# Small loads on another queue, the input in four pieces, and the first recurrence tile ahead of part of the row products

## The chip, the cores and the metric

The kernel is written for one Trainium2 chip and runs on 8 of its cores at once. The metric is the device time in microseconds (us) of the slowest core, as the median of several runs. No core waits for another: each computes its own 64 tokens and what those need, and the cores meet only in the memory that they read.

## What is computed

The reference is one hybrid block over 512 tokens of width 1024. Cut to what matters here:

```
xn   = rmsnorm(x) ;  proj = xn @ w_in + b_in            -> lru_x, lru_g, q, k, v, g_lru, g_attn
y_lru = RG-LRU(conv(lru_x)) * gelu(lru_g)               (a recurrence over all tokens)
y_attn = attention(q, k, v) over a window of 128 tokens
h    = x + (sig(g_lru) * (y_lru @ w_o_lru) + sig(g_attn) * (y_attn @ w_o_attn)) @ w_out
out  = h + PEER(rmsnorm(h))     (8 heads choose 16 of 16384 experts each; two rows gathered for each)
```

## The kernel before, in words

Each core owns 64 tokens. The recurrence needs all earlier tokens, so the column `lru_x` is computed by every core for 512 places (its own tokens last, zeros ahead), in eight tiles of 128 channels. All other columns are computed for the own tokens, or for the nearest 128.

The recurrence tiles use a split product: weight and input are each cut into an upper part (rounded to fp32r) and the rest. `x_hi[k] = round(x[k] * gain)` is made by ScalarE (L472), `x_lo[k]` by VectorE (L699), for the eight blocks k of 128 channels. The weight slab `("lru", 0)` becomes `w_hi` on ScalarE (L461, `upper`) and `w_lo` on VectorE (L687, `lower`). One tile is 24 matmuls of 128x128 by 128x512 into one PSUM bank: for each k one with `x_hi` and one with `x_lo`, and eight with `w_lo`. `first_tile` (L1161) takes block by block what has arrived, into bank 0; `lru_tile` (L1175) does the other tiles, into bank `m % 2`.

Weights come in 512 KB slabs, in the order of `SLAB_ORDER` (L59), all issued by SyncE (SP) at L398 into a ring of 17 slots. A slot is freed when TensorE has used its slab (`slab_used`), or, for a recurrence slab, when VectorE has split it (`w_lo_ready`). Nine slabs (`EARLY`) go into memory of the recurrence and wait for the last recurrence tile (`lru_done`, L388). SP therefore carries, in order: four small loads (L375 to L378), slab 0, the eight loads of `x_t` into `ib` (L401, 256 KB each, one semaphore each), slab 1, `mat`, and all other slabs.

Biases and gains lie in memory as two rows (`row_pair`, two partitions of 2688 numbers) and are spread over 128 partitions by **row products** on TensorE (L1225 to L1228): six fp32 matmuls with the two-partition operand `pair_eye`, five of 512 columns and one of 128, into banks 2 to 7, and one more (L1229) of seven columns for the mask `carried`, into bank 0. ScalarE copies them out (`spread_rows`, L449 to L454, and L467). They need the three loads counted by `row_loaded`. `vec`, the fourth small load, holds the per-channel columns; `lam` is computed from it at once (L661, L448).

TensorE's order is written out by hand: a matmul of zeros (L1223), the wait for `row_loaded` (L1224), all row products, `first_tile`, `lru_tile(1)`, then, behind waits for `row_spread` and `ss_ready` (the sum of squares), the token statistics (L1236 to L1240) and the `kv` slabs (L1217). ScalarE's order: `exp` for `lam`, two row copies, `upper(0)`, the other row copies, the eight `x_hi`, the eight squares (L474), then the square root of the statistics (L476). VectorE: `lower(0)`, the eight `x_lo`, the split of slab 1 (L704, L687), the sum of squares (L709 to L712), `near_ready` (L716).

After the recurrence tiles come the output products (L1322), the query slabs `pq0` to `pq3` (L1383), the key scores, the choice of experts (VectorE, up to L1013), and the gather of 256 rows of `u` and `v` by GpSimd (L437), with a dot product (L1101) and a weighted sum (L1426) for each.

Of the kernel before, what the change touches and what calls it, by code (L numbers as in the profile page):

```python
# [21 lines left out]
ACT = mybir.ActivationFunctionType  # L22
X = mybir.AxisListType.X

CORES = 8
P = 128
T = 512
D = 1024
KB = D // P
# [4 lines left out]
HALF = D // 2  # L34
# [59 lines left out]
def columns(widths):  # L94
    at, first = 0, {}
    for name, width in widths:
        first[name] = at
        at += width
    return first, at
# [4 lines left out]
ROW, N_ROW = columns([("kv", 512), ("q", 512), ("lru_g", 512), ("g_lru", 512), ("g_attn", 512),  # L104
                      ("g_q", 64), ("g_k", 64)])
# [4 lines left out]
EYE, N_HALVES = (ROUNDS - 1) * QDIM, N_LATE + (ROUNDS - 1) * QDIM + P  # L110
# [20 lines left out]
def released(i):  # L131

    name, n = RING_SLABS[i]
    return ("split", n + 1) if name == "lru" else ("used", FOLDED_ORDER.index((name, n)) + 1)


def build(nc, x_t, x_own, real, slabs, gates_w, sub_keys, vecs, rows, mats, lates, late_halves,
          u_emb, v_emb, out):
    with ExitStack() as ctx:
        def sb(name, shape, dt=F32, scope=ctx):  # L140
            return scope.enter_context(nc.sbuf_tensor(name, shape, dt))

        def sem(name):
            return ctx.enter_context(nc.semaphore(name))

        bank = [ctx.enter_context(nc.psum_tensor(f"bank{i}", [P, 512], F32)) for i in range(8)]


        vec = sb("vec", [P, N_VEC])
# [4 lines left out]
        carried = sb("carried", [P, CORES - 1])  # L154
# [14 lines left out]
        ib = sb("ib", [P, KB, T], F32, front)  # L169
# [48 lines left out]
        row_pair, pair_eye = pairs[0:2, 0:N_ROW], pairs[0:2, N_ROW:N_ROW + P]  # L218
        real_pair = pairs[0:2, N_ROW + P:N_ROW + P + T]
# [36 lines left out]
        def col(name, m=0):  # L256
            return vec[:, VEC[name] + m:VEC[name] + m + 1]
# [7 lines left out]
        def matof(name, n):  # L265
# [5 lines left out]


        STAT, INV_RMS, OUT_BANK = 5, 4, 1
        ROW_BANK, ROW_CHUNKS, REAL_BANK, REAL_AT = 2, (N_ROW + HALF - 1) // HALF, 0, 0


        early_ready = [sem(f"early_ready{i}") for i in range(len(EARLY))]
# [3 lines left out]
        second_hi_ready = sem("second_hi_ready")  # L281
        w_hi_ready, w_lo_ready, x_hi_ready, x_lo_ready = (
            sem("w_hi_ready"), sem("w_lo_ready"), sem("x_hi_ready"), sem("x_lo_ready"))
        x_loaded = [sem(f"x_loaded{k}") for k in range(KB)]
        vec_loaded, mat_loaded, row_loaded = sem("vec_loaded"), sem("mat_loaded"), sem("row_loaded")
        row_mm, row_spread = sem("row_mm"), sem("row_spread")
        gw_loaded, h1_loaded = sem("gw_loaded"), sem("h1_loaded")
# [40 lines left out]
        def upper_ready(m):  # L328

            return (second_hi_ready, 1) if m == 1 else (w_hi_ready, max(m, 1))  # L330

        def square_of(k):

            return xc[:, k, :] if k < PLACES else rb[:, k - PLACES, :]
# [18 lines left out]
        def place(key):  # L353

            return early[EARLY.index(key)] if key in EARLY else ring[:, RING_SLABS.index(key) % RING, :]

        def loaded(key):

            if key in EARLY:
                return early_ready[EARLY.index(key)], 16  # L360
            turn, n = divmod(RING_SLABS.index(key), RING)
            return slab_ready[n], 16 * (turn + 1)
# [9 lines left out]

        @block.sync
        def _(sp):
            sp.dma_start(row_pair, rows.rearrange("(h t) n -> h t n", h=2)[:, 0, :]).then_inc(row_loaded, 16)  # L375
            sp.dma_start(pair_eye, late_halves[:, EYE:EYE + P]).then_inc(row_loaded, 16)
            sp.dma_start(real_pair, real[0:2, :]).then_inc(row_loaded, 16)
            sp.dma_start(vec[:], vecs).then_inc(vec_loaded, 16)  # L378
            for i, key in enumerate(SLAB_ORDER):
                if i == SLAB["pq0", 0]:  # L380

                    sp.wait_ge(gated, KB)
                    sp.wait_ge(square_ready, KB)
                    sp.dma_start(h1[:], x_own).then_inc(h1_loaded, 16)
                    sp.dma_start(keys[:], sub_keys).then_inc(keys_loaded, 16)
                if key in EARLY:

                    sp.wait_ge(lru_done, KB - 1 if EARLY.index(key) == 0 else KB)  # L388
                    if EARLY.index(key) == 0:
                        sp.dma_start(bias_rows, late_halves).then_inc(halves_loaded, 16)  # L390
                    elif EARLY.index(key) == 1:
                        sp.dma_start(gain_rows, lates.rearrange("(h t) n -> h t n", h=2)[:, 0, :])\
                            .then_inc(halves_loaded, 16)
                elif RING_SLABS.index(key) >= RING:

                    what, n = released(RING_SLABS.index(key) - RING)
                    sp.wait_ge(w_lo_ready if what == "split" else slab_used, n)
                sp.dma_start(place(key), slabs[i]).then_inc(loaded(key)[0], 16)  # L398
                if i == 0:
                    for k in range(KB):  # L400
                        sp.dma_start(ib[:, k, :], x_t[:, k, :]).then_inc(x_loaded[k], 16)  # L401
                if i == 1:
                    sp.dma_start(mat[:], mats).then_inc(mat_loaded, 16)
                if i == SLAB["lru", 2]:
                    sp.dma_start(gw[:], gates_w).then_inc(gw_loaded, 16)
            sp.wait_ge(out_ready, 1)
            sp.dma_start(out, hn[:]).then_inc(out_stored, 16)
            sp.wait_ge(out_stored, 16)
# [35 lines left out]
        def _(act):  # L444
            step = Steps(act, act_step)
            a = nc.scalar.activation
            act.wait_ge(lam_e, 1)
            a(lam[:, 1, :], lam[:, 0, :], ACT.Exp).then_inc(lam_e, 1)  # L448
            def spread_rows(chunks):  # L449

                for c in chunks:
                    n = min(HALF, N_ROW - HALF * c)
                    act.wait_ge(row_mm, c + 1)
                    a(row[:, HALF * c:HALF * c + n], bank[ROW_BANK + c][:, 0:n], ACT.Copy).then_inc(row_spread, 1)  # L454

            def upper(m):
                act.wait_ge(*loaded(("lru", m)))
                if m >= 2:

                    act.wait_ge(lru_done, m - 1)  # L460
                a(w_hi[:, m % 2, :], place(("lru", m)), ACT.Copy).then_inc(w_hi_ready, 1)  # L461

            spread_rows(range(2))
            upper(0)
            spread_rows(range(2, ROW_CHUNKS))
            act.wait_ge(row_mm, ROW_CHUNKS + 1)
            a(carried[:], bank[REAL_BANK][:, REAL_AT:REAL_AT + CORES - 1], ACT.Copy).then_inc(row_spread, 1)  # L467

            act.wait_ge(vec_loaded, 16)
            for k in range(KB):  # L470
                act.wait_ge(x_loaded[k], 16)
                a(x_hi[:, k, :], ib[:, k, :], ACT.Copy, scale=col("g_mix", k)).then_inc(x_hi_ready, 1)  # L472
            for k in range(KB):
                a(square_of(k), ib[:, k, :], ACT.Square).then_inc(sq_act, 1)  # L474
            act.wait_ge(ms_ready, 1)
            a(tok_rms[:], tok_rms[:], ACT.Sqrt).then_inc(rms_ready, 1)  # L476
            act.wait_ge(spread_rms, 1)
# [667 lines left out]
        def _(pe):  # L1145
            mm = nc.tensor.matmul
# [14 lines left out]
            def first_tile():  # L1161

                pe.wait_ge(*upper_ready(0))
                for k in range(KB):
                    for x_part, ready in ((x_hi, x_hi_ready), (x_lo, x_lo_ready)):
                        pe.wait_ge(ready, k + 1)
                        mm(bank[0][:], w_hi[:, 0, cols_of(k)], x_part[:, k, :], start=(k == 0 and x_part is x_hi),  # L1167
                           stop=False)
                    if k >= KB // 2:
                        pe.wait_ge(w_lo_ready, 1)  # L1170
                        for n in (2 * k - KB, 2 * k - KB + 1):
                            last = mm(bank[0][:], w_lo[:, 0, cols_of(n)], x_hi[:, n, :], start=False, stop=(n == KB - 1))
                last.then_inc(lru_done, 1)
# [48 lines left out]
            pe.wait_ge(consts_ready, 1)  # L1222
            mm(bank[7][:], zeros[:, 0:P], zeros, start=True, stop=True)  # L1223
            pe.wait_ge(row_loaded, 48)  # L1224
            for c in range(ROW_CHUNKS):  # L1225
                n = min(HALF, N_ROW - HALF * c)
                mm(bank[ROW_BANK + c][:, 0:n], pair_eye, row_pair[:, HALF * c:HALF * c + n], start=True, stop=True)\  # L1227
                    .then_inc(row_mm, 1)  # L1228
            mm(bank[REAL_BANK][:, REAL_AT:REAL_AT + CORES - 1], pair_eye, real_pair[:, OWN - 1:T - 1:OWN],  # L1229
               start=True, stop=True).then_inc(row_mm, 1)  # L1230
            first_tile()
            lru_tile(1)
            pe.wait_ge(row_spread, ROW_CHUNKS + 1)
            pe.wait_ge(ss_ready, 1)
# [11 lines left out]
            for b in range(4):  # L1246
                last = mm(bank[INV_RMS][:, P * b:P * (b + 1)], tok_rms[:, b:b + 1].to_broadcast([P, P]), ident,
                          start=True, stop=True)
# [26 lines left out]
            for h in range(2):  # L1275
                for j in range(4):
                    for odd in range(2):
# [3 lines left out]
                                  start=True, stop=True)  # L1281
# [13 lines left out]
            for g in range(N_KV):  # L1295
                h, j = g // 2, 2 * (g % 2)
# [277 lines left out]
```

## Time and profile before

| what | value |
|---|---|
| median of 3 runs | 386.31 us (386.21 to 387.92) |
| the profiled execution: its own time | 384.13 us |
| its span (slowest core, core 5) | 382.3 us |
| spans of the eight cores | 374.7 to 382.3 us |
| TensorE matmul busy | 257.2 us, 67% |
| VectorE busy | 223.9 us, 59% |
| ScalarE busy | 109.8 us, 29% |
| GpSimd busy | 140.3 us, 37% |
| moved by DMA | 115.85 MB, mean 303 GB/s |

The span is the time from the first to the last instruction of a core; 1.8 us of the execution lie around it. Busy time is the sum over the stretches in which an engine worked; weight loads of TensorE are kept apart from matmuls. A row of the chain of waits gives start, length and the work that ended last at each point, followed back from the end.

### The profile page before, as it was taken

What the parts mean: (1) busy time and instruction counts of PE and PEld (TensorE: products, weight loads), DVE (VectorE), ACT (ScalarE), POOL (GpSimd) and SP (SyncE); (2) the same over time, 40 slices, a digit from 0 to 9 for tenths busy, and PEclk for the clock granted to TensorE, in tenths of its full rate; (3) what the DMA queues carried; (4) which work ended last, traced back from release to release, by engine and by line L of the source; (5) the groups of instructions that cost most, each with busy time, mean ns of one, the idle gap of its engine ahead of it and who ended that gap; (6) DMA issues with size and microseconds to landing.
All of it is one profiled execution on the core that took longest, in us unless ns stands there. A gap on an engine that the chain in (4) does not pass through costs nothing.

```text
span 382.3 us, 3682 instructions; the slowest of 8 cores (374.7 to 382.3 us)
## 1 busy us (share of the span) xinstructions
PE 257.2 (67%) x1250; PEld 119.0 (31%) x1250; DVE 223.9 (59%) x516; ACT 109.8 (29%) x176; POOL 140.3 (37%) x132
## 2 busy tenths in 40 slices
PE   8899999999999989855740830912725507309095
PEld 3584555555734556633200100200101102002031
DVE  1697588959999326545947037855078572460730
ACT  4742588696698103403110001100001100000000
POOL 0000000000000000756667457666476566675840
PEclk9999999999999888855675665765765955958779
DMA  6999999996799999999999999999999999999993
GB/s 111 341 325 336 327 324 330 332 320 192 184 313 334 328 334 333 294 335 306 337 311 304 309 270 287 299 328 317 319 308 303 330 324 331 327 305 328 304 331 145
DMA packets 32584, 115.85 MB, mean 303 GB/s; under 512 B 3626, under 2 KB 3884, under 8 KB 32434
## 3 DMA queue, kind: packets, MB, share of 16 engines
q0 software_dynamic: 18432, 67.12, 55.0%
q1 hardware_dynamic: 14132, 48.49, 40.0%
q8 instruction: 10, 0.16, 0.2%
q14 instruction: 10, 0.08, 0.1%
HBM read 115.33 MB, written 0.26 MB: 302 GB/s over the span
## 4 chain that ended last, share of the span: by engine, by line
DMA 44%; PE 33%; issue 10%; POOL 9%; DVE 2%; ACT 1%; POOLq 0%; DVEq 0%
DMA ring<-v_emb,expert 10%; PE bank L1204 9%; DMA rows_in<-u_emb,expert 9%; DMA rows_early<-u_emb,expert 7%; PE bank L1182 7%; DMA rows_early<-v_emb,expert 6%; DMA ring<-u_emb,expert 6%; DMA ring<-slabs 5%; POOL rows_in L437 4%; PE bank L1158 3%; POOL ring L437 3%; PE bank L1227 2%; PE bank L1193 2%; PE bank L1217 2%; PE bank L1167 2%
## 5 line engine op out<-in xcount | busy, mean ns | idle before, releaser
L437 POOL DMA_INDIRECT rows_in<-u_emb,expert x21 | 19.9, 947 | 159.9 <-DVE expert L1013 151.8
L1426 PE MATMUL bank<-ring,w_sel 128*64 128x512 f32 x100 | 34.3, 815 | 42.5 <-DVE w_sel L1115 38.3
L1101 DVE CUSTOM_DVE_ANT_0 ring<-ring,x_wide 128x1024 f32<-128x1024 f32 x26 | 31.9, 1225 | 46.4 <-DMA ring<-u_emb,expert 45.8
L617 ACT ACTIVATE acts<-dots 128x8 f32<-128x8 f32 x8 | 1.7, 208 | 154.9 <-DVEq L1104 154.9
L1426 PE MATMUL bank<-rows_early,w_sel 128*64 128x512 f32 x64 | 22.1, 815 | 33.7 <-DVE w_sel L1115 30.3
L1426 PE MATMUL bank<-rows_in,w_sel 128*64 128x512 f32 x76 | 23.1, 735 | 24.1 <-DVE w_sel L1115 21.5
L1101 DVE CUSTOM_DVE_ANT_0 rows_in<-rows_in,x_wide 128x1024 f32<-128x1024 f32 x21 | 25.7, 1226 | 21.2 <-DMA rows_in<-u_emb,expert 20.8
L437 POOL DMA_INDIRECT ring<-u_emb,expert x26 | 24.3, 936 | 24.0 <-DMA ring<-v_emb,expert 8.7
L437 POOL DMA_INDIRECT ring<-v_emb,expert x25 | 29.6, 1183 | 9.6 <-issue 7.2
L1204 PE MATMUL bank<-ring,xg_near 128*64 128x512 f32 x128 | 29.2, 599 | 0.0
L1426 PEld LDWEIGHTS bank<-ring,w_sel 128*64 128x64 f32 x100 | 7.3, 176 | 70.4 <-DVE w_sel L1115 42.4
L437 POOL DMA_INDIRECT rows_in<-v_emb,expert x19 | 24.3, 1278 | 11.5 <-issue 4.2
L1383 PE MATMUL bank<-ring,after_lower 128*64 128x128 f32 x256 | 21.3, 331 | 7.9 <-DMA ring<-slabs 7.9
L437 POOL DMA_INDIRECT rows_early<-v_emb,expert x16 | 20.8, 1302 | 11.2 <-DMA rows_in<-u_emb,expert 9.3
L1182 PE MATMUL bank<-x_hi,w_hi 128*128 128x512 f32 x56 | 22.5, 401 | 0.0
L1182 PE MATMUL bank<-x_lo,w_hi 128*128 128x512 f32 x56 | 21.9, 391 | 0.0
L1383 PEld LDWEIGHTS bank<-ring,after_lower 128*64 128x64 f32 x256 | 18.1, 168 | 11.4 <-DMA ring<-slabs 7.0
L1426 PEld LDWEIGHTS bank<-rows_early,w_sel 128*64 128x64 f32 x64 | 4.9, 174 | 50.1 <-DVE w_sel L1115 32.2
L752 DVE SCALAR_TENSOR_TENSOR xc<-lru_in,vec,xc 128x512 f32<-128x512 f32 x24 | 18.0, 750 | 2.4 <-ACT xc L497 1.8
L1426 PEld LDWEIGHTS bank<-rows_in,w_sel 128*64 128x64 f32 x76 | 5.3, 159 | 40.4 <-DVE w_sel L1115 23.0
L1101 DVE CUSTOM_DVE_ANT_0 rows_early<-rows_early,x_wide 128x1024 f32<-128x1024 f32 x9 | 11.0, 1226 | 7.5 <-DMA rows_early<-u_emb,expert 7.3
L1204 PEld LDWEIGHTS bank<-ring,xg_near 128*64 128x64 f32 x128 | 8.5, 136 | 20.1 <-issue 20.1
(269 smaller groups left out, 473.7 us busy)
## 6 DMA issues: line engine op xcount, KB each, us to landing
ring<-slabs SPq DMA_DIRECT2D x75, 512.0 KB, 17.0
rows_early<-slabs SPq DMA_DIRECT2D x8, 512.0 KB, 11.4
ib<-x_t SPq DMA_DIRECT2D x8, 256.0 KB, 8.0
keys<-sub_keys SPq DMA_DIRECT2D x1, 1024.0 KB, 18.6
gw<-gates_w SPq DMA_DIRECT2D x1, 512.0 KB, 16.1
rows_wide<-slabs SPq DMA_DIRECT2D x1, 512.0 KB, 8.8
ring<-u_emb,expert POOLq DMA_INDIRECT x26, 12.2
ring<-v_emb,expert POOLq DMA_INDIRECT x25, 12.5
```

The costliest lines, as they stand in the source:

```text
L437: pool.indirect_dma_start(rows_of(i), None, (u_emb, v_emb)[table], bass.IndirectOffsetOnAxis(expert[:, r, GROUPS * h2 + g:GROUPS * h2 + g ...
L752: ins = v.scalar_tensor_tensor(out=xc[:, m % PLACES, :], in0=lru_in[:, k:k + T], scalar=col("conv_w", 8 * k + m), in1=xc[:, m % PLACES, :] ...
L1101: v.tensor_tensor_reduce(slot, slot, x_wide[:], 1.0, 0.0, ALU.mult, ALU.add, dots[:, batch % 2, g:g + 1]).then_inc(dot_done, 1)
L1158: last = mm(bank[m % 2][:], w_lo[:, m % 2, cols_of(k)], x_hi[:, k, :], start=False, stop=(k == KB - 1))
L1167: mm(bank[0][:], w_hi[:, 0, cols_of(k)], x_part[:, k, :], start=(k == 0 and x_part is x_hi), stop=False)
L1182: mm(bank[m % 2][:], w_hi[:, m % 2, cols_of(k)], x_part[:, k, :], start=(k == 0 and x_part is x_hi), stop=False)
L1193: last = mm(bank[2 + g][to, :], gw[at, g, m, :], xc[at, m % PLACES, :], start=True, stop=True)
L1204: last = mm(bank[BANK[name]][OWN * h:OWN * (h + 1), :], x(k), w[:, HALF * h:HALF * (h + 1)], start=(k == 0), stop=(k == KB - 1))
L1217: last = mm(bank[BANK["kv"]][:], xg_near[:, k, :], w, start=(k == 0), stop=(k == KB - 1))
L1227: mm(bank[ROW_BANK + c][:, 0:n], pair_eye, row_pair[:, HALF * c:HALF * c + n], start=True, stop=True)\
L1383: last = mm(bank[QUERY_BANK[r % 2][p]][OWN * h:OWN * (h + 1), 0:P], hg_t[:, TURNED[4 * half_k + n], :], w[:, P * (2 * n + h):P * (2 * n + ...
L1426: last = mm(bank[OUT_BANK][OWN * h:OWN * (h + 1), :], w_sel[:, batch % 2, g, :], rows_of(i)[:, HALF * h:HALF * (h + 1)], start=(batch == 0 ...
```

## The change

The four small loads are issued by ScalarE, ahead of its first activation, with `real_pair` last. `ib` is loaded in four pieces of two blocks (512 KB) with four semaphores. On TensorE the first three row products come first, then `first_tile`, then the other three and the mask's, whose result goes to bank 7 from column 256, since bank 0 is by then the first tile's. On ScalarE `upper(0)` comes first, then the eight `x_hi` and the eight squares, then all row copies.

```diff
-        ROW_BANK, ROW_CHUNKS, REAL_BANK, REAL_AT = 2, (N_ROW + HALF - 1) // HALF, 0, 0
+        ROW_BANK, ROW_CHUNKS, REAL_BANK, REAL_AT = 2, (N_ROW + HALF - 1) // HALF, 7, HALF // 2
-        x_loaded = [sem(f"x_loaded{k}") for k in range(KB)]
+        x_loaded = [sem(f"x_loaded{k}") for k in range(KB // 2)]
         @block.sync
-            sp.dma_start(row_pair, rows.rearrange("(h t) n -> h t n", h=2)[:, 0, :]).then_inc(row_loaded, 16)
-            sp.dma_start(pair_eye, late_halves[:, EYE:EYE + P]).then_inc(row_loaded, 16)
-            sp.dma_start(real_pair, real[0:2, :]).then_inc(row_loaded, 16)
-            sp.dma_start(vec[:], vecs).then_inc(vec_loaded, 16)
                 if i == 0:
-                    for k in range(KB):
-                        sp.dma_start(ib[:, k, :], x_t[:, k, :]).then_inc(x_loaded[k], 16)
+                    for k in range(0, KB, 2):
+                        sp.dma_start(ib[:, k:k + 2, :], x_t[:, k:k + 2, :]).then_inc(x_loaded[k // 2], 16)
         @block.scalar
+            act.dma_start(row_pair, rows.rearrange("(h t) n -> h t n", h=2)[:, 0, :]).then_inc(row_loaded, 16)
+            act.dma_start(pair_eye, late_halves[:, EYE:EYE + P]).then_inc(row_loaded, 16)
+            act.dma_start(vec[:], vecs).then_inc(vec_loaded, 16)
+            act.dma_start(real_pair, real[0:2, :]).then_inc(row_loaded, 16)
             act.wait_ge(lam_e, 1)
             a(lam[:, 1, :], lam[:, 0, :], ACT.Exp).then_inc(lam_e, 1)
...
-            spread_rows(range(2))
             upper(0)
-            spread_rows(range(2, ROW_CHUNKS))
-            act.wait_ge(row_mm, ROW_CHUNKS + 1)
-            a(carried[:], bank[REAL_BANK][:, REAL_AT:REAL_AT + CORES - 1], ACT.Copy).then_inc(row_spread, 1)
-
             act.wait_ge(vec_loaded, 16)
             for k in range(KB):
-                act.wait_ge(x_loaded[k], 16)
+                act.wait_ge(x_loaded[k // 2], 16)
                 a(x_hi[:, k, :], ib[:, k, :], ACT.Copy, scale=col("g_mix", k)).then_inc(x_hi_ready, 1)
             for k in range(KB):
                 a(square_of(k), ib[:, k, :], ACT.Square).then_inc(sq_act, 1)
+            spread_rows(range(ROW_CHUNKS - 1))
+            act.wait_ge(row_mm, ROW_CHUNKS + 1)
+            spread_rows(range(ROW_CHUNKS - 1, ROW_CHUNKS))
+            a(carried[:], bank[REAL_BANK][:, REAL_AT:REAL_AT + CORES - 1], ACT.Copy).then_inc(row_spread, 1)
         @block.tensor
-            for c in range(ROW_CHUNKS):
-                n = min(HALF, N_ROW - HALF * c)
-                mm(bank[ROW_BANK + c][:, 0:n], pair_eye, row_pair[:, HALF * c:HALF * c + n], start=True, stop=True)\
-                    .then_inc(row_mm, 1)
+            def row_products(chunks):
+                for c in chunks:
+                    n = min(HALF, N_ROW - HALF * c)
+                    mm(bank[ROW_BANK + c][:, 0:n], pair_eye, row_pair[:, HALF * c:HALF * c + n],
+                       start=True, stop=True).then_inc(row_mm, 1)
+            row_products(range(3))
+            first_tile()
+            row_products(range(3, ROW_CHUNKS))
             mm(bank[REAL_BANK][:, REAL_AT:REAL_AT + CORES - 1], pair_eye, real_pair[:, OWN - 1:T - 1:OWN],
                start=True, stop=True).then_inc(row_mm, 1)
-            first_tile()
             lru_tile(1)
```

## Rows read from the trace of the kernel before

**Rows 1.** Stages of core 5: busy time of each engine, clock, DMA share, GB/s.

```profile
28.00:86.00 58.00, 58.00 (x297) 32.00 (x296) 43.08 (x105) 40.01 (x53) 0.00 (x0) 1.00 1.00 328
86.00:105.00 19.00, 19.00 (x109) 11.89 (x109) 18.36 (x31) 12.47 (x19) 0.00 (x0) 1.00 0.68 188
105.00:144.00 39.00, 37.32 (x252) 17.91 (x248) 23.94 (x43) 19.26 (x27) 0.00 (x0) 0.91 1.00 327
152.00:382.00 230.00, 109.78 (x456) 35.97 (x452) 117.95 (x288) 19.26 (x44) 140.07 (x128) 0.67 0.96 307
```

**Rows 2.** Chain of waits of core 5, 86 to 152 us: start, length, what.

```profile
100.02 1.81 PE bank L1158 x8
...
123.25 20.69 DMA ring<-slabs
...
151.79 0.18 DVE expert L1013
```

**Rows 3.** Timeline of SP's queue on core 5, 84 to 123 us.

```profile
102.16 5.91 SPq L398 DMA_DIRECT2D rows_early<-slabs  x8
108.12 7.85 SPq L398 DMA_DIRECT2D ring<-slabs  x8
```

**Rows 4.** Chain of waits of core 5, 0 to 30 us.

```profile
3.60 8.84 PE bank L1227 x10
...
13.19 0.73 ACT x_hi L472
...
14.05 4.90 PE bank L1167 x10
...
22.76 3.63 PE bank L1182 x16
26.38 1.81 PE bank L1158 x8
28.20 0.79 PE bank L1237 x8
...
29.19 1.91 PE bank L1217 x4
```

**Rows 5.** Timeline of core 5, 0 to 30 us: start, length, engine, line, operation.

```profile
0.75 0.35 SPq L375 DMA_DIRECT2D pairs<-rows  x1
...
2.24 0.43 SPq L398 DMA_DIRECT2D ring<-slabs  x1
...
7.34 0.60 ACT L454 ACTIVATE row<-bank 128x512 f32<-128x512 f32 x1 [1.11 <-PE bank L1227]
...
8.36 1.06 ACT L461 ACTIVATE w_hi<-ring 128x1024 fp32r<-128x1024 f32 x1 [0.42 <-DMA ring<-slabs]
...
12.46 0.77 ACT L454 ACTIVATE row<-bank 128x512 f32<-128x512 f32 x2 [1.11 <-PE bank L1227]
...
13.19 5.01 ACT L472 ACTIVATE x_hi<-ib,vec 128x512 fp32r<-128x512 f32 x8
...
18.11 3.21 ACT L474 ACTIVATE xc<-ib 128x512 f32<-128x512 f32 x6
...
24.75 1.42 DVE L712 TENSOR_TENSOR rb<-rb 128x512 f32<-128x512 f32 x2
```

**Rows 6.** Loads of `x_t` on core 5, by tile `ib`: first two, then last two.

```profile
L401 SPq DMA_DIRECT2D ib<-x_t x2: 424/426/429, 2.7 to 3.2; - x2
...
DMA to landing us min/median/max: 7.9/8.0/8.1
...
L401 SPq DMA_DIRECT2D ib<-x_t x2: 759/770/782, 7.9 to 8.7; - x2
...
DMA to landing us min/median/max: 7.4/7.5/7.6
```

**Rows 7.** Chain of waits of core 0, 0 to 35 us.

```profile
14.05 4.22 PE bank L1167 x10
18.27 0.46 PE bank L1172 x2
...
21.47 3.63 PE bank L1182 x16
25.10 1.81 PE bank L1158 x8
```

## The prediction, made before the changed kernel ran

> **What bounds the kernel now.** I read the stage table first. From 28 to 86 us TensorE is busy all 58.00 of 58 us and DMA is full at 328 GB/s. From 86 to 105 TensorE is still busy all 19.00 us, but the DMA share falls to 0.68. From 105 on DMA is at 1.00, and at 0.96 from 152 to the end, with TensorE busy less than half of that last stage [rows 1]. So the front is TensorE's, and the rest, some 60% of the span, is the DMA's.
>
> Next the chain of waits, for the hand-over. The last lower part of a recurrence tile ends at 101.83; the chain then runs on TensorE to 123, waits 20.69 us for slabs of the query weights, and reaches the first choice of experts at 151.79 [rows 2]. SP's timeline says why those slabs come when they do: the eight early slabs are issued at 102.16, right behind the last recurrence tile, and eight more at 108.12 [rows 3]. In the stretch before, the DMA had starved on this very wait. From there on its stream has no gap. So the end of the kernel hangs on the end of recurrence tile 7, with fixed bytes behind it, and a shift of TensorE's front should pass through one for one.
>
> Last the chain of the first 30 us. On core 5 the row products fill TensorE from 3.60 to 12.44 (ten instructions, 8.84 us), then come ScalarE's copy and its first `x_hi`, 0.73 us, and the first tile's start at 14.05. The tile ends at 22.76, the second (3.63 + 1.81) at 28.20 [rows 4]. The input is not what the tile waits for: the second block, the last of the first two loads, has landed at 3.18 + 8.1 = 11.3 [rows 6], while ScalarE makes the first `x_hi` only at 13.19, because its row copies, which wait for TensorE, stand ahead in its order [rows 5].
>
> **The change part by part.** The sum is made at one point, the end of the second recurrence tile: 28.20 on core 5, and 26.91 (25.10 + 1.81) on core 0 [rows 4, 7].
>
> *Small loads to ScalarE.* SP's first slab is issued at 2.24, behind four small loads begun at 0.75 [rows 5]: a head start of 1.49 us for slab 0 and the input. ScalarE pays as much, ahead of its table load and of `exp`; its next work was `exp` and the row copies behind the first product, so I price that at nothing; if it stalls in issuing, `upper(0)` is late next. The mask's load, now fourth, can hold the row products back: below by nothing, above by one place in the queue, about 0.4 us (1.49 over four issues). I take nothing, as the matmul of zeros holds TensorE until 3.60 anyway [rows 4]. No row shows small loads sharing the engines with a slab from another queue; between 0 and about 2 us, I take 0 since the products are not the last thing that the tile waits for, as the next part shows.
>
> *Input in four pieces.* Half as many issues on SP, with the same bytes and the same order. The first piece must bring two blocks. The second landed at 11.3; with the head start, 9.8. Bounds: 11.3, if the engines and not the issue set the landing, and about 8.5, if pieces of twice the row size get through better. The last block landed at 8.7 + 7.4 = 16.1 [rows 6]; with the head start at 14.6. The eight `x_hi` at 5.01/8 = 0.63 us apart [rows 5] then run from 9.8 to 15.9, the last two held by the last piece (14.6 + 2 x 0.63). The DMA page of the Trainium skill (DMA: Bandwidth & Descriptors, "Issuing engines are not separate DMA queues") says that starting transfers on several engines saves only the sequencer's issue time. It speaks against any gain in bandwidth, and by it the head start is the most that this part gives; it is the first rival below.
>
> *First tile ahead.* Copies of the row products start at 7.34 and, three products later, at 12.46 [rows 5], so a product takes 1.71 us, and the third is done at 7.34 + 1.71 = 9.05. The tile starts at the later of this and the first `x_hi`: on core 5, 9.8 + 0.73 + 0.14 = 10.7 (0.14 is the step before 14.05). The tile took 8.71 us on core 5 and 7.42 on core 0 [rows 4, 7], because TensorE began it at the lower clock of 1.2 GHz (ten matmuls in 4.90 and 4.22 us) and rose to 2.4 on the way (16 in 3.63). The rise came 4 to 6 us after the tile began, not during 9 us of row products. I take 8.1, the middle: end 18.8.
>
> *Moved products.* Three products and the mask's cost 13.19 - 9.05 = 4.1 us at the lower clock. Behind the tile they meet the upper one: an fp32 product of 512 columns took 1.91/2 = 0.96 us [rows 4]. Two of these, a quarter for the one of 128 columns, and 0.2 for the mask's (eight one-column ones took 0.79) make 2.3: end 21.1. Bounds 2.3 and 4.1.
>
> *Second tile:* 5.44 us, end 26.5. Gain on core 5: 28.20 - 26.5 = **1.7 us**. On core 0, should the products and not the input be the floor: 9.05 + 0.14 = 9.2, and 9.2 + 8.1 + 2.3 + 5.44 = 25.0, gain 1.9. With the early landing core 5 too starts at 9.2 and gains 3.2.
>
> *Late copies on ScalarE.* TensorE waits for all row copies before the statistics. Their new place is behind the `x_hi` and eight squares. Squares took 3.21 for six, so 4.3 for eight; five copies at 0.60 and 0.5 for the rest make 3.5: done at 15.9 + 4.3 + 3.5 = 23.7, or 25.2 with the last block at 16.1. TensorE asks at 26.5. Hidden, with 1.3 us to spare at worst. The square root's table load then falls behind the copies, still ahead of the statistics. VectorE's sum of squares ended at 26.17, two us ahead of its use [rows 5]; it starts behind the `x_lo` and moves with them, so it is the next thing late once the gain passes 3 us.
>
> **Sum.** Core 5 gives 1.7, core 0 1.9, the early landing 3.2; I take 2.1. The profiled execution took 384.13, hence 382.0; the median is 2.2 above it, hence **384.2 us**. Over the bounds the gain is 0.9 to 3.4, or 382.9 to 385.4. A measurement of this kernel can tell about 0.5%, 1.9 us, from no change, so the forecast lies on that border.
>
> **The rivals.**
> *The input lands no earlier.* If startup and not SP's issue sets the landing, the first piece is in at 11.3 and the tile starts at 12.2: end of tile two at 28.0, gain 0.2, **386.1 us**. For it: the first pair took 8 us from issue to landing, on an idle SP [rows 6]. Against: slab and input were queued behind four loads. Chance 0.17.
> *The shift is lost downstream.* TensorE arrives early, but the slabs come at the DMA's pace, or the last stage ends by what the memory gives. For it: DMA is at 1.00 also from 28 to 86 [rows 1]. Against: TensorE never waited there, and DMA starved afterwards. Gain 0 to 1, **385.8 us**. Chance 0.13.
> *The clock falls again* (slower). The row products are what TensorE did for 9 us at 1.2 GHz without a rise [rows 4]. Put behind the tile, three of them could let the clock fall; then they cost 4.1, not 2.3, and the second tile starts at the lower clock. A rise 4 to 6 us into it costs half of that, 2 to 3. Total 1.8 + 2.5 = 4.3 against 2.1 gained: 2.2 us slower, **388.5 us**. It decides once the clock's loss passes 2.1; against it, one-column products between the tile and the `kv` slabs left the clock up [rows 4]. The Trainium skill (TensorE: Matmul & The Clock Gate, Part 1) makes the half rate the default that activity releases. That TensorE stayed low under gapless row products is all in this trace that bears the rival out. Chance 0.08.
> The remaining 0.62 is the forecast. That the change does not do what it says I leave out: all four places are plain reorderings.
>
> **How the numbers follow.** Of the forecast's 0.62, some 0.46 lies above 1.9 us of gain; with a little from a faster landing, faster is 0.48. The rest of it with the first two rivals is 0.44 for the same, and 0.08 slower. The range takes the forecast's bounds, 382.9 widened by 0.4 for the spread of the runs, and reaches to the first two rivals with the same spread: 382.5 to 386.6.
>
> **What would show it.** Right: in the chain, row products end near 9.1, the first tile starts between 9.2 and 10.7, the moved products follow it at 0.96 us each, tile two ends near 26.5, and tile 7 and the early slabs stand about 2 us ahead of 101.8 and 102.2. First piece landed near 9.8. Wrong: a first tile at 12, moved products at 1.7 us each, a wait for the row copies ahead of the statistics, or a tile 7 that is early and an end that is not.

## The result and the profile after

The change made the kernel slower: 390.17 us (389.72 to 390.5, 4 runs) against 386.26, ratio 1.0108 with a 95% interval of 1.0083 to 1.0132. The forecast was 384.2, in a range of 382.5 to 386.6. In the profiled execution of the changed kernel the cores span 382.8 to 388.3 us. Core 5, whose rows stand ahead of the prediction, spans 385.0.

The chain of waits of core 5 in the changed kernel, 0 to 40 us (start, length, what; it answers to [rows 4]):

```profile
1.98 8.19 DMA pairs<-real
10.16 0.04 issue
10.21 5.48 PE bank L1228 x6
15.69 4.47 PE bank L1166 x10
...
23.37 2.13 PE bank L1228 x6
25.50 0.12 PE bank L1234 x2
25.63 5.46 PE bank L1181 x16
31.08 1.81 PE bank L1157 x8
32.89 0.79 PE bank L1241 x8
```

The second tile ends at 32.89, against 28.20 [rows 4]: 4.7 us later. The rows give the parts. The first tile starts at 15.69 instead of 14.05 (+1.6). It takes 7.7 instead of 8.7 (-1.0). The moved products add 2.25. The second tile's first 16 matmuls take 5.46 instead of 3.63 (+1.8). What holds the front is the first line: the mask's load, 4 KB, the fourth and last of the small ones, issued at 1.98, lands 8.19 us later. TensorE waits for it, so three row products that used to start at 3.60 start at 10.21. Over the eight cores they start at 8.0 to 11.1 us instead of 3.5, and the first tile follows at once behind them on every core.

The timeline of the same core shows who else waits:

```profile
1.56 0.39 ACTq L445 DMA_DIRECT2D vec<-vecs  x1
1.98 0.68 ACTq L446 DMA_DIRECT2D pairs<-real  x1
...
10.16 0.21 ACT L448 ACTIVATE lam<-lam 128x8 f32<-128x8 f32 x1 [6.19 <-DVE lam L661]
10.27 1.04 ACT L461 ACTIVATE w_hi<-ring 128x1024 fp32r<-128x1024 f32 x1
...
11.22 4.99 ACT L467 ACTIVATE x_hi<-ib,vec 128x512 fp32r<-128x512 f32 x8
...
25.32 0.77 ACT L454 ACTIVATE row<-bank 128x512 f32<-128x512 f32 x2 [0.26 <-PE bank L1228]
```

`exp` stands first in ScalarE's order and needs `vec`. So `upper(0)` and all `x_hi` wait for `vec` too, and start at 10.27 and 11.22. This second delay is hidden here: the first `x_hi` is there some 4 us before the row products end at 15.69. The landing of `vec` before, then in the changed kernel, then of the first input piece, by tile:

```profile
L378 SPq DMA_DIRECT2D vec<-vecs x1: 360/360/360, 1.8 to 1.8; - x1
...
DMA to landing us min/median/max: 2.1/2.1/2.1
...
L445 ACTq DMA_DIRECT2D vec<-vecs x1: 388/388/388, 1.6 to 1.6; - x1
...
DMA to landing us min/median/max: 8.2/8.2/8.2
...
L397 SPq DMA_DIRECT2D ib<-x_t x1: 418/418/418, 1.2 to 1.2; - x1
...
DMA to landing us min/median/max: 6.6/6.6/6.6
```

The input piece was in at 1.2 + 6.6 = 7.8 us, `vec` at 1.56 + 8.2 = 9.8. The piece of 512 KB, issued 0.4 us before the 65 KB of `vec`, was in 2 us before it. The DMA view by queue shows where the small loads were. q1 is SyncE's queue, q10 ScalarE's; the columns are packets, MB and share of the engines' time, in the windows 0 to 4, 4 to 6 and 6 to 8 us:

```profile
q1 hardware_dynamic: 134, 0.52, 38.4%
q10 hardware_dynamic: 3, 0.02, 3.9%
...
q1 hardware_dynamic: 120, 0.44, 87.4%
q10 hardware_dynamic: 17, 0.01, 3.9%
...
q1 hardware_dynamic: 91, 0.32, 62.8%
q10 hardware_dynamic: 119, 0.06, 20.3%
```

In the first 4 us three packets of the small loads (0.02 MB) move beside 134 of slab and input (0.52 MB), and 119 of them, nearly all of `vec`, only between 6 and 8 us. The engines were not full in that time: both queues together held them for 42%, 91% and 83% of the three windows. Across the eight cores `vec` lands 6.4 to 9.1 us after its issue, against 1.9 to 2.4 before.

Downstream the shift runs on. SP's timeline, which answers to [rows 3]:

```profile
106.86 5.43 SPq L394 DMA_DIRECT2D rows_early<-slabs  x8
112.33 10.25 SPq L394 DMA_DIRECT2D ring<-slabs  x8
```

The early slabs go out at 106.86 instead of 102.16, again 4.7 us later. The end of the core moves less: its span grows from 382.3 to 385.0 us, by 2.7.

### The profile page after: what moved, and what is told of

It is laid out like the page before. It is cut to its first block, busy times and chain, and to the rows that moved or that the text cites. A ratio compares the mean times of both kernels' runs of the same rounds, so it can differ in the third digit from the quotient of the medians.

```text
span 388.3 us, 3679 instructions; the slowest of 8 cores (382.8 to 388.3 us)
## 1 busy us (share of the span) xinstructions
PE 246.4 (63%) x1250; PEld 115.9 (30%) x1250; DVE 223.4 (58%) x516; ACT 109.3 (28%) x176; POOL 138.7 (36%) x132
## 4 chain that ended last, share of the span: by engine, by line
DMA 45%; PE 18%; issue 12%; DVE 11%; POOL 9%; ACT 4%; ACTq 0%; SPq 0%; POOLq 0%; DVEq 0%
DMA ring<-v_emb,expert 9%; DMA rows_in<-v_emb,expert 7%; DMA ring<-u_emb,expert 7%; DMA rows_early<-u_emb,expert 6%; DMA ring<-slabs 5%; DMA rows_in<-u_emb,expert 5%; POOL rows_in L433 4%; PE bank L1181 3%; DMA rows_wide<-u_emb,expert 3%; POOL ring L433 2%; POOL rows_early L433 2%; PE bank L1430 2%; DMA pairs<-real 2%; PE bank L1228 2%; PE bank L1203 2%
## 5 line engine op out<-in xcount | busy, mean ns | idle before, releaser
L1430 PE MATMUL bank<-ring,w_sel 128*64 128x512 f32 x100 | 29.5, 709 | 49.2 <-DVE w_sel L1114 43.0
L1100 DVE CUSTOM_DVE_ANT_0 ring<-ring,x_wide 128x1024 f32<-128x1024 f32 x26 | 31.9, 1225 | 49.5 <-DMA ring<-u_emb,expert 36.0
L1430 PE MATMUL bank<-rows_in,w_sel 128*64 128x512 f32 x76 | 24.4, 784 | 27.3 <-DVE w_sel L1114 22.4
L1430 PE MATMUL bank<-rows_early,w_sel 128*64 128x512 f32 x64 | 20.2, 754 | 29.8 <-DVE w_sel L1114 27.7
L433 POOL DMA_INDIRECT ring<-v_emb,expert x25 | 31.2, 1248 | 12.2 <-issue 5.4
L433 POOL DMA_INDIRECT rows_in<-v_emb,expert x19 | 22.4, 1181 | 13.3 <-issue 5.9
L1387 PE MATMUL bank<-ring,after_lower 128*64 128x128 f32 x256 | 19.7, 303 | 7.9 <-issue 5.6
L433 POOL DMA_INDIRECT rows_early<-v_emb,expert x16 | 20.0, 1252 | 10.6 <-DMA rows_in<-u_emb,expert 7.4
L1181 PE MATMUL bank<-x_hi,w_hi 128*128 128x512 f32 x56 | 23.5, 420 | 0.0
L1181 PE MATMUL bank<-x_lo,w_hi 128*128 128x512 f32 x56 | 22.9, 408 | 0.0
L1387 PEld LDWEIGHTS bank<-ring,after_lower 128*64 128x64 f32 x256 | 16.5, 152 | 11.1 <-issue 10.7
## 6 DMA issues: line engine op xcount, KB each, us to landing
rows_early<-slabs SPq DMA_DIRECT2D x8, 512.0 KB, 12.3
```

The costliest lines, as they stand in the source:

```text
L433: pool.indirect_dma_start(rows_of(i), None, (u_emb, v_emb)[table], bass.IndirectOffsetOnAxis(expert[:, r, GROUPS * h2 + g:GROUPS * h2 + g ...
L1100: v.tensor_tensor_reduce(slot, slot, x_wide[:], 1.0, 0.0, ALU.mult, ALU.add, dots[:, batch % 2, g:g + 1]).then_inc(dot_done, 1)
L1181: mm(bank[m % 2][:], w_hi[:, m % 2, cols_of(k)], x_part[:, k, :], start=(k == 0 and x_part is x_hi), stop=False)
L1387: last = mm(bank[QUERY_BANK[r % 2][p]][OWN * h:OWN * (h + 1), 0:P], hg_t[:, TURNED[4 * half_k + n], :], w[:, P * (2 * n + h):P * (2 * n + ...
L1430: last = mm(bank[OUT_BANK][OWN * h:OWN * (h + 1), :], w_sel[:, batch % 2, g, :], rows_of(i)[:, HALF * h:HALF * (h + 1)], start=(batch == 0 ...
```

## The experiments

Times are ratios to the kernel before, run on the same chip in the same session; its own median was 384.75, 380.80 and 380.93 us in the three sessions. "Tile two" is the end of the second recurrence tile, the median over the eight cores of the profiled execution: 27.5 us before, 32.3 in the changed kernel. A core's clock "fell" when its second tile took markedly longer than at the upper clock.

### One part undone, or one part alone

`loads_on_sp`: the changed kernel with the small loads back on SyncE.

```diff
 @block.sync
+            sp.dma_start(row_pair, ...); sp.dma_start(pair_eye, ...); sp.dma_start(real_pair, ...); sp.dma_start(vec[:], vecs)
 @block.scalar
-            act.dma_start(row_pair, ...); act.dma_start(pair_eye, ...); act.dma_start(vec[:], vecs); act.dma_start(real_pair, ...)
```

> The changed kernel with one part undone: the four small loads are issued by SyncE again, ahead of the first slab. Theory (starved loads): beside the slab and the input on the other queue the small loads landed at 7 to 11 us, and held the row products and the first tile. With them back, the row products start at 3.6 us as before the change and the first tile starts at 11 to 12 us instead of 13.5 to 16.6. The clock still falls in the second tile (5.46 us instead of 3.63 for its first 16 matmuls), so the total is 385.5 to 387 us, level with the kernel before. Rival (only the clock costs): if the late loads lie beside other work, the total stays at 389 to 390.

Measured: 0.9991 (0.9975 to 1.0008), tile two at 28.5. The first tile starts at 9.97 to 12.15 us. This one edit takes back the whole loss. The chain of core 4, where the clock fell all the same:

```profile
19.41 2.13 PE bank L1228 x6
21.54 0.12 PE bank L1234 x2
21.66 5.46 PE bank L1181 x16
27.12 1.83 PE bank L1157 x8
```

It fell in three cores of eight (5.46), and in the five others those 16 matmuls took 3.85.

`only_loads_on_act`: the kernel before with the small loads on ScalarE and nothing else.

```diff
 @block.sync
-            (the four small loads)
 @block.scalar
+            act.dma_start(row_pair, ...); act.dma_start(pair_eye, ...); act.dma_start(vec[:], vecs); act.dma_start(real_pair, ...)
             act.wait_ge(lam_e, 1)
```

> The kernel before with one part of the change alone: the four small loads issued by ScalarE. Theory (starved loads): row products start at 9 to 11 us instead of 3.6; all of them stand ahead of the first tile, so the whole delay reaches it: first tile near 19 to 21 us, total 391 to 393 us. Rival (queue does not matter): the row products start within 0.5 us of 3.6 and the total is 386.

Measured: 1.0107 (1.0088 to 1.0126), tile two at 31.9; the clock fell in no core. Alone it costs as much as the whole change. The chain of core 2:

```profile
1.99 7.73 DMA pairs<-real
9.72 0.04 issue
9.76 8.91 PE bank L1227 x10
...
20.29 4.90 PE bank L1167 x10
```

The row products start at 6.7 to 9.8 us over the cores, somewhat less late than expected, and the total, 388.9 us, stays below the expected 391 to 393.

`only_four_pieces`: the kernel before with the input in four pieces.

```diff
-                    for k in range(KB):
-                        sp.dma_start(ib[:, k, :], x_t[:, k, :]).then_inc(x_loaded[k], 16)
+                    for k in range(0, KB, 2):
+                        sp.dma_start(ib[:, k:k + 2, :], x_t[:, k:k + 2, :]).then_inc(x_loaded[k // 2], 16)
```

> The kernel before with the input loaded in four pieces instead of eight. The first x_hi is made at 13.2 us, when the second pair of blocks has long landed, so both theories expect no change: 386.3 within 0.7 us. What it tells is the landing: first piece at 11.3 us on the slow cores if the bytes set it, earlier if larger rows get through better; in that case slab 1 and later slabs land earlier too.

Measured: 0.9991 (0.9974 to 1.0008), tile two at 27.5. No change, as both theories had it. The first piece is in at 8.2 to 11.7 us over the cores, median 9.7. In the changed kernel, where it is issued 1.5 us earlier, it is in at 6.9 to 9.6, median 8.2: the head start reached the landing.

`only_order`: the kernel before with the orders on TensorE and ScalarE alone.

```diff
-            (all row products and the mask's)
+            row_products(range(3))
             first_tile()
+            row_products(range(3, ROW_CHUNKS))
+            (the mask's)
             lru_tile(1)
... (ScalarE's order as in the changed kernel)
```

> The kernel before with the order alone changed: three row products, first tile, the other products, and the row copies behind the squares on ScalarE; loads on SyncE, eight pieces. Theory (the clock falls under the moved products): first tile starts at 11 to 12 us, two to three us earlier, the moved products cost 2.25 us, the second tile 7.3 instead of 5.4 us; total 385.5 to 387. Rival (the clock fell because the tile started late, not because of the products): second tile 5.4 us, total 384 to 385.

Measured: 1.0021 (0.9997 to 1.0045), tile two at 28.1. The interval includes no change. The first tile starts at 9.1 to 12.3 us instead of 14.05, but the moved products follow it and the clock fell in five cores. The order alone gave nothing. By the prediction's own sum it was worth 0.2 us where the input is in only at 11.3, and 1.9 where the products are the floor.

### Is it the queue or the company?

`loads_first`: the changed kernel, but SyncE waits for the small loads before the first slab.

```diff
+                if i == 0:
+                    sp.wait_ge(row_loaded, 48)
+                    sp.wait_ge(vec_loaded, 16)
                 sp.dma_start(place(key), slabs[i]).then_inc(loaded(key)[0], 16)
```

> The changed kernel, small loads still issued by ScalarE, but SyncE waits until they have landed before it issues the first slab. Theory (the small loads starve beside the slab and input on the other queue): alone they land 2 us after issue, row products start at 3.6 to 4.2 us, the first slab is issued at 4 and the input lands 1.5 to 2 us later than with everything on SyncE: first tile at 13 to 14 us, total 1.5 to 2 us above the kernel with its loads on SyncE, 1 to 1.5 us above before, well under the changed kernel (ratio to before 1.003 to 1.005 instead of 1.011). Rival (ScalarE's queue itself is slow for such loads): they land at 7 us or later even so, first tile past 16 us, ratio 1.01 or more.

Measured: 1.0038 (1.0012 to 1.0065), tile two at 29.5. The timeline of core 0:

```profile
1.97 0.30 ACTq L449 DMA_DIRECT2D pairs<-real  x1
3.45 0.38 SPq L397 DMA_DIRECT2D ring<-slabs  x1
...
3.53 5.49 PE L1231 MATMUL bank<-pairs 2*128 2x512 f32 x6
```

Issued by ScalarE as before, but with nothing beside them, the small loads are in by 3.45, and `vec` lands 1.8 to 1.9 us after its issue in all eight cores. So ScalarE's queue is not slow; what delayed them was the company of the 2.5 MB that SyncE issued at the same time. Whether they met at the DMA engines or on the way there is not shown. The first slab then goes out at 3.45 to 3.71 us on seven cores and at 4.79 on core 5, against 2.24 [rows 5], which this variant pays.

### The clock behind the moved products

`products_between`: from `loads_on_sp`, the products behind the first tile set one by one between the matmuls of the second. Here `lru_tile(1, {k: product})` makes the product behind the two matmuls of block k.

```diff
             row_products(range(3))
             first_tile()
-            row_products(range(3, ROW_CHUNKS))
-            (the mask's)
-            lru_tile(1)
+            lru_tile(1, {1: lambda: row_products([3]), 3: lambda: row_products([4]), 5: lambda: row_products([5]),
+                         6: mask_product})
```

> Loads on SyncE, four pieces, first tile ahead, but the three moved products and the mask's are set one by one between the matmuls of the second tile instead of in one block ahead of it. Theory (the clock falls because a stretch of nothing but two-partition products stands behind the first tile): the clock stays at 2.4 GHz in all eight cores; second tile with products takes 7.6 to 7.8 us from the first tile's end instead of 7.9 to 9.5; 0.5 to 1 us faster than with the block (ratio to before 0.996 to 0.998). Rival (the clock falls anyway, by the time since the rise): falls in as many cores as before, no gain.

Measured: 1.0051 (1.0026 to 1.0076), tile two at 31.1. The theory behind it is refuted: the clock fell in five cores of eight, and for longer. From the end of the first tile to that of the second it takes 12.1 to 12.2 us in these, and 9.1 to 9.2 in the three others, against 7.9 for the block in cores that kept the clock. TensorE's timeline of core 0:

```profile
20.27 0.39 PE L1181 MATMUL bank<-x_hi,w_hi 128*128 128x512 f32 x1
...
21.27 1.12 PE L1230 MATMUL bank<-pairs 2*128 2x512 f32 x2
22.32 0.50 PE L1181 MATMUL bank<-x_hi,w_hi 128*128 128x512 f32 x1
...
23.45 1.12 PE L1230 MATMUL bank<-pairs 2*128 2x512 f32 x2
24.50 0.80 PE L1181 MATMUL bank<-x_hi,w_hi 128*128 128x512 f32 x1
25.09 0.63 PE L1181 MATMUL bank<-x_lo,w_hi 128*128 128x512 f32 x1
```

Up to 24 us a full matmul follows the one before in 0.23 us, afterwards in 0.43. On this core the fall comes behind the second long product, with four full matmuls between the two.

`products_twice`: from `loads_on_sp`, products 3 to 5 made twice.

```diff
             first_tile()
+            for c in range(3, ROW_CHUNKS): mm(bank[ROW_BANK + c][:, 0:n], pair_eye, row_pair[...], start=True, stop=True)
             row_products(range(3, ROW_CHUNKS))
```

> Loads on SyncE, four pieces, first tile ahead, and the row products 3 to 5 made twice behind the first tile (the same result written twice). Theory (clock): 2.1 us more of the products, and the clock falls in all eight cores instead of about half, costing 1.6 us and more in each: 3 to 4 us slower than with the block made once (ratio to before 1.007 to 1.01). Rival (the fall has nothing to do with the products): only their own 2.1 us come on top, and as many cores as before keep the clock, ratio 1.004 to 1.005.

Measured: 1.0101 (1.0072 to 1.013), tile two at 31.6. The clock fell in all eight cores; in four of them even the second set of products ran at the lower clock (2.5 to 3.2 us instead of 1.94).

`four_ahead_between` and `four_ahead_block`: a fourth product ahead of the first tile, and the rest set between, or in one block.

```diff
-            row_products(range(3))
+            row_products(range(4))
             first_tile()
-            row_products(range(3, ROW_CHUNKS))
+            row_products(range(4, ROW_CHUNKS))
... (the block version; in the other, in place of the last line)
+            lru_tile(1, {1: lambda: row_products([4]), 4: lambda: row_products([5]), 6: mask_product})
```

> As the one before, with four row products ahead of the first tile. The fourth ends at 10.8 us, while the first tile waits for the input until 10 to 13 us in all but one core, so it is free there and 0.96 us come off behind the tile: 0.5 to 1 us faster than with three ahead, ratio to before 0.994 to 0.997. Rival: the products and not the input hold the tile; then it starts at 11 us in all cores and nothing is gained.

> Loads on SyncE, four pieces, four row products ahead of the first tile, the fifth, the sixth and the mask's in one block behind it. Theory (what counts is how many two-partition products TensorE meets behind the tile, not whether they stand in one block): with one long product fewer the clock stays up in all or nearly all cores, as it did with the same products set between the matmuls; ratio to before 0.995 to 0.999. Rival (setting them between is what helped): the clock falls in the second tile in about half of the cores, ratio 1.000 to 1.003.

Measured: between 0.9971 (0.9949 to 0.9994), tile two at 27.3; in a block 0.9955 (0.9932 to 0.9977), tile two at 26.2. The clock fell in no core of either. With one long product behind the tile in place of two the clock stayed up in both forms, so their number matters; setting them between the matmuls does not help and costs 0.8 us itself (7.9 against 7.1 us from the end of the first tile to that of the second). The chain of core 5 in the block version:

```profile
2.71 7.37 DMA ib<-x_t
...
11.04 4.94 PE bank L1166 x10
...
19.65 1.27 PE bank L1228 x4
20.92 0.12 PE bank L1234 x2
21.04 3.89 PE bank L1181 x16
```

`five_ahead_block` and `all_ahead`: the same edit with `range(5)`, and with all products and the mask's ahead of the tile.

> As the one before, with five products ahead: the fifth ends at 12.5 us, so the first tile starts there in every core; behind it stand 0.7 us of small products and the clock stays up. Second tile ends near 26.6 us, about 0.9 before the kernel before: ratio 0.995 to 0.999. Rival (the input, not the products, sets the tile even at 12.5): starts spread to 13 us and the gain is gone.

> All row products ahead of the first tile as in the kernel before; what stays of the change is ScalarE's order (x_hi and squares ahead of the row copies) and the four pieces. The first tile starts at 13.1 instead of 14.05 us, since ScalarE makes the x_hi while the row products run; no product stands behind the tile and the clock stays up. Second tile ends 0.9 us earlier, ratio 0.997 to 0.999. Rival: the row copies, now behind the squares, are late for the statistics; then it is level with before.

Measured: 0.9956 (0.9937 to 0.9975), tile two at 26.4, and 0.9966 (0.9948 to 0.9983), tile two at 26.4. The first tile starts at 12.42 in every core with five, and at 13.07 to 13.26 with all. The three intervals overlap, so they do not rank four, five and all; each is faster than the kernel before. `all_ahead` keeps of the change only ScalarE's order, `x_hi` ahead of the row copies, and the four pieces, which alone changed nothing; so most of what there is to gain is in that order.

`four_ahead_eight_pieces`: `four_ahead_between` with the eight input loads of the kernel before.

> The fastest so far (four products ahead, the others between the matmuls of the second tile), with the input in eight pieces. Theory: the first block lands by itself, up to 1 us earlier, and the first tile starts at 10.7 us in more cores; but each later block comes no earlier and SyncE issues four loads more: level with four pieces within 0.2%. Rival (the larger rows of the four pieces get through better): 0.3% slower or more.

Measured: 0.9979 (0.9959 to 0.9998), tile two at 26.8, against 0.9971 with four pieces. The number of pieces makes no difference that can be seen.

**All together.** How the shift of tile two became time:

| kernel | tile two, us from before | total, us from before (ratio times median) | cores in which the clock fell |
|---|---|---|---|
| changed kernel | +4.8 | +4.2 | 6 |
| only_loads_on_act | +4.5 | +4.1 | 0 |
| products_twice | +4.2 | +3.8 | 8 |
| products_between | +3.7 | +1.9 | 5 |
| loads_first | +2.1 | +1.4 | 5 |
| loads_on_sp | +1.1 | -0.3 | 3 |
| only_order | +0.6 | +0.8 | 5 |
| only_four_pieces | 0.0 | -0.3 | 0 |
| four_ahead_between | -0.1 | -1.1 | 0 |
| four_ahead_eight_pieces | -0.7 | -0.8 | 0 |
| all_ahead | -1.0 | -1.3 | 0 |
| five_ahead_block | -1.1 | -1.7 | 0 |
| four_ahead_block | -1.3 | -1.7 | 0 |

The first two columns come from different executions, and the clock's fall differs from one to the next, so they differ, by up to 1.8 us. Still they rise together, over a range of 6 us.

## Why the prediction was wrong, point by point

**What bounds the kernel** held in the main: a shift at tile two reached the early slabs undiminished (4.7 us on core 5). At the end 3.9 us of it are left by the medians of the kernel (390.17 against 386.26) and 2.7 on core 5 itself, so "one for one" was a little too much, and the rival of a shift lost downstream held in small part. The stretch from 105 to 144 us, counted as the DMA's, has TensorE busy 37.32 of 39 us as well [rows 1]; the 60% are the part from 152 on.

**Small loads to ScalarE: the step that failed.** The prediction bounded their delay by 0 to about 2 us and took 0, "since the products are not the last thing that the tile waits for"; the mask's load it priced at 0 to 0.4, and took 0 there too. In the changed kernel `vec` takes 6.4 to 9.1 us to land instead of 1.9 to 2.4, and the mask's load, issued at 1.98, holds the row products of core 5 until 10.21 instead of 3.60, 6.6 us. So the products were the last thing after all: they ended at 15.69 and the tile started there. Being fourth explains little of it, since `vec`, the third, was in only 0.4 us before (9.75 against 10.17); no run changes the order of the small loads. The trace of before held no row with two queues in use at once, and the upper bound of 2 us came from no row. The nearest row was the input's own landing, 7.4 to 8.1 us behind a slab [rows 6]: from 1.98 on, this would have put the products at about 10. The first slab was indeed issued 1.49 us earlier, and the first piece landed at 7.8, before the 8.5 to 11.3 forecast, but the row products and, on ScalarE, `exp`, `upper(0)` and the `x_hi` stood behind the small loads. "`upper(0)` is late next" named the right place for a wrong reason. The bounds were not carried through either: "0.9 to 3.4" leaves out the input at 11.3, which by the same sum gains 0.2, and the moved products at 4.1, which take 1.8 more; the range reaches to the first and not to the second. The head start and the late loads are one edit, so the part that was to bring the gain is the part that cost it.

The Trainium skill (DMA: Bandwidth & Descriptors, "Issuing engines are not separate DMA queues") says that transfers from several engines run on the same 16 DMA engines and interleave. The trace agrees as far as it goes: from 4 to 6 us packets of both queues move, 120 and 17. The prediction took from the page that there is no bandwidth to gain. It did not ask what a small load loses that no longer stands ahead of the large ones in one queue. That the runs show: `vec` lands in 1.8 to 1.9 us alone and in 6.4 to 9.1 in company.

**Input in four pieces** was priced right, at nothing beyond the head start. The rival that the input lands no earlier did not come true: the first piece was in at 7.8 us on core 5.

**First tile ahead** was right in mechanism. With the loads on SyncE, and so without the head start, it starts at 10.0 to 12.2 us, against 14.05. Its 8.1 us were 7.7 on core 5 of the changed kernel. It takes 7.8 to 10.4 us in `loads_on_sp`, longest on core 5, where its matmuls wait for a later `x_hi`; the sum had no term for that.

**Moved products:** forecast 2.3, measured 2.13 + 0.12 = 2.25.

**The clock falls again** was a rival at 0.08, and it happened, though not as the main cause. With it the first 16 matmuls of the second tile took 5.46 us against 3.63, 1.8 more, in six of eight cores, and 3.85 in the two that kept the clock. That is less than the 4.3 written there, since the products themselves still ran at the upper clock. Over the four kernels with three products and the mask's in a block behind the tile, the clock fell in 19 of 32 cores. The row that spoke against it, one-column products of 128 partitions that left the clock up, was no likeness of 2 us of two-partition ones; nine microseconds of the latter without a rise were, and had been read.

**Late copies on ScalarE** were hidden: the last ended near 26.1, with TensorE asking at 32.9.

The late loads and the clock together turned a forecast gain of about 2 us into a loss of 4. The late loads are the cause that was shown alone in both directions: added to the kernel before they cost 1.07%, taken out of the changed kernel they give it back. They are not the whole distance, though: without them the change is still only level with before (0.9991), with the clock down in three cores and the head start gone too. The clock's part was varied by the number of products, and rests on counts of cores in one profiled execution of each kernel. Why ScalarE's packets got so few turns in the first microseconds, though both queues had work, stays open.

## What to carry to other kernels

A small load that the first instructions need belongs ahead of the large ones in the same queue; on another queue it has no such place, and should be priced at the large transfers' own landing time, as it came out here, until a trace says better. Work that is moved into a gap should be priced by what TensorE does around it too: behind 2 us of two-partition products the clock fell here for the full ones that followed, in 19 of 32 cores, and doing one more of them in the idle stretch ahead cost nothing here. When an in-order engine waits for a load, ask what stands behind that wait: here every `x_hi` stood behind an `exp` of eight columns, hidden only because TensorE waited longer still.

## What was not expected of the hardware

- A small load on its own queue did not get through beside large ones on another: 3 packets of the small loads moved against 134 of the large ones in the first 4 us. Alone, the largest of the small loads, `vec`, lands in 1.8 to 1.9 us.
- The clock fell while TensorE was busy without a gap. With at least two long two-partition products behind the first tile it fell in some cores (24 of 40 over the five kernels that made them once, block or between), with four of them in eight of eight, with one or none in 0 of 40 over the five kernels from `four_ahead_between` on.
- Whether it falls differs between cores that run the same instructions: in `loads_on_sp` cores 4, 6 and 7 fell, the others did not.
- The granted clock of the profile does not show the first stretch at the lower clock. It reads 1.00 from the start, while ten matmuls of 512 columns took 4.90 us [rows 4] and later ones 0.23 each. The later falls it does show: 0.79 for 25 to 28 us on core 5 of the changed kernel. Stages of core 5, before from 5 to 10 us (row products) and from 14 to 20 (first tile), then changed; the clock is the third number from the right:

```profile
5.00:10.00 5.00, 5.00 (x7) 1.99 (x6) 0.55 (x1) 2.73 (x4) 0.00 (x0) 1.00 0.77 146
14.00:20.00 6.00, 5.95 (x13) 4.37 (x14) 5.96 (x10) 6.00 (x11) 0.00 (x0) 1.00 1.06 372
...
25.00:28.00 3.00, 3.00 (x13) 2.41 (x12) 1.65 (x7) 2.17 (x5) 0.00 (x0) 0.79 1.03 333
...
33.00:36.00 3.00, 3.00 (x19) 2.01 (x19) 1.55 (x10) 0.21 (x1) 0.00 (x0) 1.00 1.00 341
```
